# First group's q, k and v by native products, six selections moved into the x1 steps, and the first variance moved ahead of a modulation unit

## The edit

Three things are done. First, q, k and v of group 0 are native products from the ring, with an unsplit input: n_plain, eight copies that ACT makes after the fourth pooling tile in free halves of four tiles. The splits of these 24 weight tiles (ACT's copy, DVE's remainder) go away; the two gate tiles that DVE had lowered during the last head go to ACT and POOL at head(8). Second, the six selections behind norm(1) of group 1 go into its x1 steps, three of the 24 parts after each step's addition; POOL's loads of their scores move to the places in SCORES_AT. Third, group 0's first inverse stands on DVE ahead of the fourth modulation unit, its root on ACT ahead of the first two weight copies, and ACT waits for x alone (x_landed). The diff, without the declarations of semaphores:

```diff
@@ -56,8 +56,12 @@
 UNITS_GROUP = 21
-SPLIT_TILES = 4 + 3 * HEADS + 2 * KC
-LATE_TILES = 2 * SPLIT_TILES
+PLAIN = (0, 1, 2)
+SPLIT_HEAD = (0, 3)
+SPLIT_TILES = 4 + SPLIT_HEAD[0] * HEADS + 2 * KC
+SCORES_AT = (0, 3, 4, 6, 7, 8)
+LATE = 4 + 3 * HEADS + 2 * KC
+LATE_TILES = SPLIT_TILES + LATE
 Z_SEARCHES = 3 * (KC // 2 - 1) + 1
@@ -159,6 +163,7 @@
         spare = (ovar[:, :, SEQS[0]:SEQS[0] + 2 * P], obuf[:, :, SEQS[0]:SEQS[0] + 2 * P])
+        n_plain = [x[:, j, SEQS[0]:2 * SEQS[0]] for x in (qkraw, vh, amix, sq) for j in range(2)]
         c_row = hbuf[:, :, SEQS[0]:SEQS[0] + 2 * P]
@@ -327,7 +333,7 @@
                 if g == 0:
-                    sp.dma_start(hbuf[:, :, 0:S], x_t[g]).then_inc(group_in, 16)
+                    sp.dma_start(hbuf[:, :, 0:S], x_t[g]).then_inc(x_landed, 16)
                     for x, home in enumerate((ovar, obuf)):
@@ -368,7 +374,7 @@
                     sp.wait_ge(x1_copied, tbase[g] + S // P)
-                    sp.dma_start(hbuf[:, :, 0:SEQS[g + 1]], x_t[g + 1]).then_inc(group_in, 16)
+                    sp.dma_start(hbuf[:, :, 0:SEQS[g + 1]], x_t[g + 1]).then_inc(x_landed, 16)
                     constants_of(g + 1)
@@ -556,12 +562,12 @@
                 def gate_tile(c, m):
-                    return 4 + 3 * HEADS + 2 * c + m, 2 if isinstance(c, int) and (c, m) == (1, 0) else m
+                    return 4 + SPLIT_HEAD[g] * HEADS + 2 * c + m, 2 if isinstance(c, int) and (c, m) == (1, 0) else m
 ...
                 nsq = 2 * KC * g
-                pe.wait_ge(group_in, 48 * (g + 1))
                 after(pe, keyed_copied, 8 * g)
                 sum_squares(nsq)
+                pe.wait_ge(group_in, 32 * (g + 1))
@@ -624,8 +630,18 @@
                         after(pe, free_sem, free_n)
-                        n, j = 3 * h + (4 + i), i
-                        last = split_product(bank, (n, j), int(part[0] * KC), int(part[1] * KC))
+                        k0, k1 = int(part[0] * KC), int(part[1] * KC)
+                        if g == 0 and i in PLAIN:
+                            if k0 == 0:
+                                u = b + 1 + par_
+                                pe.wait_ge(unit_in[u % 2], 16 * ((h - par_) // 2) + 16 * (u // 2 + 1))
+                                if isinstance(h, int) and h == 0:
+                                    pe.wait_ge(n_shifted, KC)
+                            for k in range(k0, k1):
+                                last = mm(ps[:, bank, 0:S], wtile(b + 1 + par_, i)[:, k, :], n_plain[k],
+                                          start=k == 0, stop=k == KC - 1, skip_group_check=True)
+                        else:
+                            last = split_product(bank, (SPLIT_HEAD[g] * h + (4 + i), i), k0, k1)
                         if part[1] == 1:
@@ -944,15 +960,19 @@
-                act.wait_ge(group_in, 48 * (g + 1))
+                act.wait_ge(x_landed, 16 * (g + 1))
                 squares(nsq)
                 b = ubase[g]
+                if g == 0:
+                    act.wait_ge(var_ready, 1)
+                    A(rstd[:, 0:S], rstd[:, 0:S], ACT.Sqrt).then_inc(rstd_ready, 1)
                 for c in range(2):
 ...
                                    ).then_inc(w_hi_ready, 1)
-                act.wait_ge(var_ready, 2 * g + 1)
-                A(rstd[:, 0:S], rstd[:, 0:S], ACT.Sqrt).then_inc(rstd_ready, 1)
+                if g:
+                    act.wait_ge(var_ready, 2 * g + 1)
+                    A(rstd[:, 0:S], rstd[:, 0:S], ACT.Sqrt).then_inc(rstd_ready, 1)
@@ -977,8 +997,12 @@
                         split_weights(1 + c, b, c + 2)
-                    if c:
+                    if c and not (g == 0 and c - 1 in PLAIN):
                         split_weights(c - 1, b + 1, c - 1)
+                if g == 0:
+                    for c in range(KC):
+                        act.wait_ge(n_split, c + 1)
+                        A(n_plain[c], hbuf[:, c, 0:S], ACT.Identity, bias=mod[:, c, 0:1]).then_inc(n_shifted, 1)
@@ -1038,12 +1062,16 @@
-                        split_weights(i, b + 1 + par_, i, later=(h - par_) // 2)
+                        if not (g == 0 and i in PLAIN):
+                            split_weights(i, b + 1 + par_, i, later=(h - par_) // 2)
 ...
                     if not do_proj:
+                        if g == 0:
+                            for m in range(2):
+                                split_weights(m, b + 9, m)
                         split_weights(2, b + 10, 0)
@@ -1535,6 +1563,11 @@
             for x, home in enumerate((ovar, obuf)):
+                if x:
+                    dve.wait_ge(sq_summed, KC)
+                    ts(rstd[:, 0:SEQS[0]], ps[:, 2, 0:SEQS[0]], 1.0 / D, EPS, ALU.mult, ALU.add)
+                    dve.drain()
+                    V.reciprocal(rstd[:, 0:SEQS[0]], rstd[:, 0:SEQS[0]]).then_inc(var_ready, 1)
                 dve.wait_ge(ada_in[x], 16)
@@ -1555,8 +1588,9 @@
-                    dve.wait_ge(sq_summed, nsq + KC * (n + 1))
-                    inverse(rstd[:, 0:S], ps[:, 2, 0:S], D).then_inc(var_ready, 1)
+                    if g or n:
+                        dve.wait_ge(sq_summed, nsq + KC * (n + 1))
+                        inverse(rstd[:, 0:S], ps[:, 2, 0:S], D).then_inc(var_ready, 1)
                     dve.wait_ge(rstd_ready, 2 * g + n + 1)
@@ -1628,16 +1662,6 @@
-                    def lower(hh, p_, i):
-
-                        if g == 0 and do_proj:
-                            if i == 2 and isinstance(h, int) and h == 0:
-                                dve.wait_ge(w_lo_ready, 6)
-                            dve.wait_ge(w_hi_ready, 3 * hh + (5 + i))
-                            o = ((ubase[0] + 1 + p_) % 2) * UNIT + i * TILE
-                            tt(w_lo[:, i, :], ring[:, o:o + TILE], w_hi[:, i, :].bitcast(F32), ALU.subtract
-                               ).then_inc(w_lo_ready, 1)
-
@@ -1646,7 +1670,6 @@
                         mix(1)
-                    lower(h, par_, 2)
                     if do_att:
@@ -1654,7 +1677,6 @@
                         head_variance(h - 2)
-                    lower(h + 1, 1 - par_, 0)
                     if do_att and B > 2:
@@ -1662,7 +1684,6 @@
                         later_unit(x)
-                    lower(h + 1, 1 - par_, 1)
                     if do_att and not two:
@@ -1739,15 +1760,15 @@
                         in1=obuf[:, c, 0:S], op0=ALU.mult, op1=ALU.add).then_inc(x1_ready, 1)
+                    if g:
+                        for part in range(3 * c, 3 * c + 3):
+                            n = Z_SEARCHES + part // 4
+                            search(True, n, 16 * n, part % 4)
                 for k in range(KC):
 ...
                 norm(1, obuf)
-                if g:
-                    with dve.Fori(Z_SEARCHES, 16) as i:
-                        for part in range(4):
-                            search(True, i, 16 * i, part)
@@ -2041,9 +2062,6 @@
                         head_weights(h, h % 2)
-                    elif h == 0:
-                        for i in range(2):
-                            lower(4 + i, i, b + 1, i)
                     window(h, WINDOWS[h])
@@ -2052,16 +2070,16 @@
                     load_scores(pool, True, 0)
-                for c in range(1 - g, KC):
+                for c in range(KC):
                     for m in range(2):
-                        lower(4 + 3 * HEADS + 2 * c + m, 2 if (c, m) == (1, 0) else m, b + 9 + c, m)
+                        lower(4 + SPLIT_HEAD[g] * HEADS + 2 * c + m, 2 if (c, m) == (1, 0) else m, b + 9 + c, m)
                     if g and c >= 2:
 ...
             for t in range(2 * KC):
-                lower(SPLIT_TILES + t, t % 3, ubase[1] + 17 + t // 4, t % 4)
-                if t >= Z_SEARCHES:
-                    load_scores(pool, True, t)
+                lower(LATE + t, t % 3, ubase[1] + 17 + t // 4, t % 4)
+                if t in SCORES_AT:
+                    load_scores(pool, True, Z_SEARCHES + SCORES_AT.index(t))
```

More of the change, by code:

```diff
@@ L213, in build @@
         consts_in = sem("consts_in")
-        group_in = sem("group_in")
+        group_in, x_landed = sem("group_in"), sem("x_landed")
         phase = sem("phase")
@@ L222, in build @@
         scaled, n_rounded, n_split = sem("scaled"), sem("n_rounded"), sem("n_split")
+        n_shifted = sem("n_shifted")
         z_rounded, z_split = sem("z_rounded"), sem("z_split")
```

## The program it belongs to

```python
mod = silu(c) @ w_ada + b_ada                # sh1, sc1, gt1, sh2, sc2, gt2
h = rmsnorm(x, g_norm1) * (1 + sc1) + sh1
proj = h @ w_in                              # 4 pooling tiles, then q, k, v of 8 heads
y_pool = multiscale_pool(proj[..., :512]) @ w_pool_out
y_att = diff_attention(q, k, v) @ w_att_out  # rotary, two softmaxes a head
gates = sigmoid(h @ w_gate + b_gate)
x = x + gt1 * ((g_pool * y_pool + g_att * y_att) @ w_out)
h2 = rmsnorm(x, g_norm2) * (1 + sc2) + sh2
x = x + gt2 * peer(h2)     # 8 heads: top 16 of 128 keys twice, top 16 of 256 sums, 16384 experts
y = rmsnorm(x, g_final)
```

## Where the time went without the edit

| | |
|---|---|
| median of 3 runs | 3101.39 us (3099.80 to 3103.02) |
| the profiled execution's own time | 3097.11 us |
| its span, first to last instruction | 3095.3 us |
| mean granted TensorE clock | 0.974 |
| busy: PE, DVE, ACT, POOL | 92%, 74%, 46%, 23% of the span |
| where: group 0's trunk, group 1's trunk, experts | up to about 410 us, to about 1060 us, the rest |

### Its profile

The page is one execution under the profiler, slowest core; times in us unless marked ns, Lnnn a source line. Parts: engine busy times, 40 slices in busy tenths (PEclk is TensorE's granted clock), DMA queues, the critical chain, the costliest instruction groups (busy, mean ns, idle before and its releaser), DMA issues.

```text
span 3095.3 us, 48562 instructions
## 1 busy us (share of the span) xinstructions
PE 2843.9 (92%) x15271; PEld 2435.4 (79%) x15271; DVE 2282.9 (74%) x4138; ACT 1430.4 (46%) x2717; POOL 699.3 (23%) x412
## 2 busy tenths in 40 slices
PE   4778889998998779999999999999999999999997
PEld 3667766664666668989889888889999999999996
DVE  5978515664874898889999999777767767776776
ACT  3432134443124494456666666644444444444443
POOL 3103014320222103433333333411111111111110
PEclk9989999999999899999999999999999999999998
DMA  6546632211333338656667566698777777778773
GB/s 254 194 159 261 248 111 80 82 56 54 119 114 140 117 163 281 214 187 213 205 225 241 181 226 236 204 386 322 276 270 282 278 268 283 276 269 282 276 271 119
DMA packets 227751, 651.75 MB, mean 211 GB/s; under 512 B 15328, under 2 KB 132448, under 8 KB 202464
## 3 DMA queue, kind: packets, MB, share of 16 engines
q1 hardware_dynamic: 188960, 447.47, 41.8%
q0 software_dynamic: 19200, 136.32, 12.2%
q10 hardware_dynamic: 19520, 67.11, 5.6%
HBM read 591.60 MB, written 59.24 MB: 210 GB/s over the span
## 4 chain that ended last, share of the span: by engine, by line
PE 55%; DVE 23%; DVEq 7%; issue 6%; ACT 4%; DMA 3%; SPq 1%; POOL 0%; ACTq 0%; PEldq 0%; PEld 0%
PE ps L833 38%; PE ps L542 6%; PE ps L527 4%; DVE arena L1480 2%; DVE u_lo L1784 2%; PE ps L554 1%; DVE cand L1460 1%; DMA ring<-in_weights 1%; DVE bestf L1441 1%; ACT hot2g L1236 1%; DVE hot L1763 1%; DVEq L1459 1%; DVE cand L1424 1%; DVE c_lo L1811 1%; PE ps L873 1%
## 5 line engine op out<-in xcount | busy, mean ns | idle before, releaser
L833 PE MATMUL ps<-h_b,u_hi 128*128 128x384 f32 x2048 | 521.8, 335 | 2.3 <-DVE u_lo L1784 2.3
L833 PE MATMUL ps<-v_hi,c_hi 128*128 128x512 f32 x1280 | 502.6, 393 | 7.3 <-POOL v_lo L2071 4.2
L833 PE MATMUL ps<-v_lo,c_hi 128*128 128x512 f32 x1280 | 502.5, 393 | 0.0
L833 PE MATMUL ps<-v_hi,c_lo 128*128 128x512 f32 x1280 | 501.3, 392 | 0.0
L2071 POOL TENSOR_TENSOR v_lo<-raw_v,v_hi 128x1024 fp32r<-128x1024 f32 x128 | 319.6, 2496 | 642.8 <-ACT v_hi L1213 642.8
L833 PE MATMUL ps<-h_a,u_hi 128*128 128x256 f32 x2048 | 383.2, 288 | 6.4 <-DVE u_lo L1784 6.4
L1224 ACT CAST c_hi<-coef 128x256 fp32r<-128x256 f32 (+1 forms) x256 | 117.9, 461 | 581.1 <-PE ps L833 317.2
L833 PEld LDWEIGHTS ps<-h_b,u_hi 128*128 128x128 f32 x2048 | 373.0, 188 | 12.6 <-DVE u_lo L1784 2.8
L2004 POOL TENSOR_TENSOR w_lo<-ring,w_hi 128x1024 fp32r<-128x1024 f32 x80 | 196.3, 2461 | 719.0 <-ACT w_hi L969 575.0
L833 PE MATMUL ps<-h_b,u_lo 128*128 128x384 f32 x1024 | 343.7, 336 | 0.0
L2076 POOL DMA_INDIRECT staged<-in_rows,sel_t x128 | 129.9, 1015 | 909.6 <-DVE hot2g L1850 884.3
(11 more groups left out here) (200 smaller groups left out, 5242.6 us busy)
## 6 DMA issues: line engine op xcount, KB each, us to landing
raw_u<-in_table SPq DMA_DIRECT2D x256, 512.0 KB, 5.4
raw_v<-in_table SPq DMA_DIRECT2D x256, 512.0 KB, 4.2
ring<-in_weights SPq DMA_DIRECT2D x44, 2048.0 KB, 7.8
gate_scratch<-staged ACTq DMA_DIRECT2D x8, 4096.0 KB, 13.4
arena<-in_weights ACTq DMA_DIRECT2D x24, 1024.0 KB, 9.2
gate_in<-gate_scratch SPq DMA_DIRECT2D x64, 384.0 KB, 5.6
gate_in<-gate_scratch SPq DMA_DIRECT2D x64, 256.0 KB, 4.3
gate_scratch<-staged ACTq DMA_DIRECT2D x2, 3840.0 KB, 16.0
```

What stands on the lines that cost most here:

```text
L833: last = mm(out, a, b_, start=start and x == 0, stop=stop and x == len(pairs) - 1, skip_group_check=True)
```

## On the chip

The kernel needs nearly the same time, 0.26% more.

Over 19 executions of each kernel on the same chip the median went from 3100.15 to **3108.73 us**: a ratio of 1.0026, interval 1.0019 to 1.0033, 8.6 us slower by the medians. The forecast was 3105.7, 4.3 us slower. The profiled executions lie 13.2 us apart in their spans (3095.3 and 3108.5), so a reading of the two traces explains 13.2, of which some 5 are the spread of single executions.

A forecast was written before the change was run, and what follows sets the result against it. DVE was taken to bound group 0's heads, PE group 1's x1 steps. Group 0 wins 19.3 us (2 + 18.4 - 1.1), the selections lose 23.6: 4.3 slower, 3105.7 us, range 3094 to 3115.

The forecast's parts named there:

- the case named as likeliest: Whole kernel: DVE and PE level in the heads, DVE bounding the x1 steps; 4.3 us slower, 3100 to 3111, chance 0.50.
- Start-up: Group 0's first norm: with the early inverse the scaling starts at 39.6 and not at 43.15, 3.6 us won.
- The pause: Before head 0's q: PE waits for ACT's eight n_plain shifts, 3.5 us instead of 0.46, 3.1 us lost.
- the named worst case: Behind the pause: PE may start at 1.2 GHz, a loss of 2.5 us.
- Heads 2 to 7: Group 0's heads: period falls from 17.87 to 14.8 us as DVE and PE come out level, 18.4 us won.
- the rival's 16.0: Group 0's heads: PE and its waits become the bound, 16.0 us a head, 11.5 us slower overall; chance 0.15.
- head(8), POOL's two extra lowerings: Group 0's last head: they fall into ACT's wait for its weight unit and cost nothing; 1.1 us lost there otherwise.
- The selections: Group 1's x1 steps: DVE becomes the bound, second norm 32.8 us late; net 23.6 us lost.
- The rival of 2.2 each: x1 steps: each POOL lowering holds DVE up at full price, 2.2 us, 12 us slower overall; chance 0.17.
- The remark that PE would run at half speed: x1 steps: PE, standing 4 us of each 10, would run at half speed, changing no sum.
- The wait that goes: Trunk's end, behind the peer queries: ACT's wait of 9.16 us for the last selection goes.
- The predicted signs: New profile: scaling from 39.6, pause near 3.5, heads 14.5 to 15 apart, second norm 80 us after the first addition.

The follow-up runs named there:

- The undone part: Changed kernel with group 0's early inverse and root put back behind the last modulation unit, ACT still waiting for x alone: 3110.19 us, ratio 1.0028.
- The shifts between the copies: Changed kernel with ACT's eight n_plain shifts placed between its copies of the pooled sums instead of behind the last: 3106.65 us, ratio 1.0022.
- the run with the selections alone: Kernel before with only the six selections, and POOL's loads of their scores, moved into group 1's x1 steps: 3122.76 us, ratio 1.0072.
- the run with two selections: Changed kernel with only two selections in the x1 steps, one part a step, and four behind the second norm: 3077.03 us, ratio 0.9924.

## Looking back

### Why the prediction was right or wrong

The time lies in the range, and the case named as likeliest came: heads level between DVE and PE, x1 steps bound by DVE. But the sum did not come out by its own terms, and 8.6 us are twice its middle of 4.3. It gave 19.3 won and 23.6 lost; the traces give 12.9 and about 21, so that misses partly cancel. And that 3105.7 lies only 3 us from the measured time owes 1.2 to the kernel before, whose median came out lower than the one shown. Both are luck.

- **Start-up, "3.6 us won": wrong.** The scaling did start at 39.5 (39.6 forecast). The step took three scalings at the 3.09 us of the earlier trace rows and named no cover for POOL. Those 3.09 were already beside the end of its second lowering (one scaling elsewhere takes 0.47); now both lowerings fall on them. The undone part shows what the early inverse left: 0.35 us, nothing in the time. The rest of the 1.3 us at the first pooling product stays in that run too; ACT's two copies start there at 38.4, and at 39.4 in the kernel before.
- **The pause, "3.1 us lost": right as a wait** (0.46 to 3.75), and the clock behind it was the named worst case: 24 records in 7.91 us instead of 5.45, at 0.68 instead of 1.00. The shifts between the copies show both together to cost 4.5 us. From the start to the maxima of the loop's first head 0.6 us was won, not 2, within the bounds of -1.3 to 4.5.
- **Heads 2 to 7, "14.8 us a head": mechanism right, size short.** 15.26 in five periods, since DVE waits 0.4 to 0.5 us a head for the rotation of k, the wait that the step named as next but priced within its middle, and 0.4 more every second head. Five periods won 2.6 each instead of 3.1. PE's own work was overestimated, 15.0 against 14.44, and the rival's 16.0 did not come.
- **head(8), POOL's two extra lowerings "cost nothing": wrong**, and the largest miss of the group. They did run beside ACT's wait for the ring unit, where I had put them. But DVE was not idle there: it had its last sums to do, and the exponential waits for the maxima behind them. The last period was 18.95 instead of 14.8, 4.2 us, close to the uncovered price of 2.4 each that the step itself names. Delaying them brought the maxima 4.2 us forward, the exponential 2.5 and the time some 4. The Trainium skill, page "SBUF — State Buffer", section "SBUF: two separate sides", says that GpSimd and a DVE instruction with two SBUF inputs take an exclusive lock in turn. The trace agrees: the sum with two inputs went from 1.22 to 3.35 us.
- **The selections, "32.8 us" in the x1 steps: right.** 30.1 were measured. The lowerings there cost 8.0 us: L1472 takes 9.6 us for six where six of 0.42 would be 2.5, L1477 1.9 where six of 0.17 would be 1.0. That is 1.1 for each of the seven ahead of the norm, and I took 1.2 for eight. The mean was right, the picture behind it was not: 7.1 of the 8.0 lie on two instructions, and three lowerings cost next to nothing. The rival of 2.2 each fell. The remark that PE would run at half speed in these steps came in part: their mean granted clock was 0.85, and it cost nothing, as DVE waited for PE only 0.5 us behind the first addition.
- **The wait that goes, 9.16: right.** 8.8 us were won behind the norm.
- **Not in the prediction:** 3.1 us of what the heads won are gone before group 1's x1 steps, and 1.6 behind the trunk. Both can't be told from the spread of single executions: from the first exponential behind the heads to group 1's first addition the changed kernel takes 716.5 us and the kernel before 713.4, but the run with the selections alone, which has the heads and gates of the kernel before, takes 716.0.

The predicted signs stood: scaling at 39.5, a pause of 3.75, 77 us to the second norm against 80, no wait for a selection. "The exponentials after the last head waiting for a weight unit" did not: they waited for maxima that POOL had held up.

### What to carry to other kernels

When work is moved under another engine's time, fill only the idle time of a step: one part of 2 to 3.5 us in 4.7 cost nothing, three cost 30 us, and the wait to be removed was shorter than one of the six pieces that were moved. An instruction that changes its engine has to be placed in time before it is called free: ask what the engine that it can hold up, here DVE, has to do in just those microseconds, even where another engine stands waiting. And when two engines come out level, expect their waits for one another on top of the longer one.

### What the runs showed of the hardware

A lowering on POOL does not slow DVE evenly. In the x1 steps the instructions that look for maxima and indices kept their 0.28 to 0.43 us beside it, while single tensor-tensor, scalar and cast instructions took up to the rest of the lowering: a cast went from 0.18 to 1.05 us in the run with two selections, a tensor-tensor from 0.42 to 5.16 us where two lowerings ran back to back. And taking work from PE did not shorten the heads: with a quarter of the native products gone its granted clock fell to a mean of 0.89 to 0.90 in two of five periods, and these became longer (15.76 and 16.32) than any with the full work. The Trainium skill, page "TensorE: Matmul & The Clock Gate", section "HAM oscillation — how this bites in real kernels", describes pauses that bring the clock down again; these two periods agree, at pauses of 2.79 and 1.96 us. But the other three, at pauses of 1.79, 2.25 and 2.38, kept a clock of 1.00, so the length of a single pause does not tell here.
